# A planned two-layer decoder kernel: wide GpSimd products in quarters, and all orders and PSUM banks planned anew

## Chip, cores and metric

The kernel runs on the 8 cores of one Trainium2 chip. Each core takes one of the 8 prompts and 16 of the 128 decode sequences; the cores do not exchange data. The time is that of the slowest core in one execution, in microseconds (us), and the figure for a kernel is the median of several executions.

## The reference

One inference step of a two-layer trunk on x_prompt (8 x 2048 tokens, width 1024, with 16 learned tokens ahead) and x_sample (128 x 8 tokens, with states).

```python
def _trunk(h, segs, states, p):
    for layer in range(DEPTH):                      # 2 layers
        if layer % 2 == 0:
            mixed, ... = _even_mixer(h, ...)        # SSD heads and RG-LRU channels
        else:
            mixed, ... = _odd_mixer(h, ...)         # GLA heads and HGRN heads
        h = _layer_norm(ALPHA * h + mixed, ...)
        h = _layer_norm(ALPHA * h + jnp.square(jax.nn.relu(h @ w1)) @ w2, ...)
```

The even mixer projects h with w_in_even, runs a causal convolution of width 4 over 20 blocks of 128 channels, the SSD recurrence over 16 heads and a gated linear recurrence over 1024 channels, and projects with w_out_even. The odd mixer projects with w_in_odd, runs 4 GLA heads and 8 HGRN heads (linear attention with decay), and projects with w_out_odd. The MLP has 4096 hidden columns. For the decode tokens the states are read, multiplied by a decay, updated and written back.

## The kernel before

**Passes.** Activations lie with channels on partitions and tokens on the free axis. A core works in 10 passes: passes 0 to 4 are layer 0 on 512, 512, 512, 512 and 144 tokens, passes 5 to 9 are layer 1 on the same blocks. The 144 tokens of passes 4 and 9 are the last 16 of the prompt and the 128 decode tokens (16 sequences of 8). A pass is a mixer, the output projection, a LayerNorm, the MLP and a second LayerNorm. Recurrent states pass from one pass to the next, so the mixer of pass p+1 can run while the MLP of pass p is still going.

**Items.** Each engine's program is a list of items, written kind.index.part; the n-th time a word appears it belongs to the n-th pass that has it. Those that matter here:
- cv, z, s1, s2, s3, gn, rg1, rg2: the even mixer (convolution blocks, gate, SSD, norm, recurrence); c0a to c5: the odd mixer.
- op.0 to op.7: output projection, 16 matmuls each (yT_s by a piece in wm_s).
- lsm, lnAm, lnBm: first LayerNorm, which writes the MLP's input hbm_s; lsf, lnAf, lnBf: the second.
- p1.0 to p1.31: MLP up, 8 matmuls each (hbm_s by a piece in wf_s); ACT takes the relu (rl), and the square is taken on DVE or, for odd ones in passes 0 to 3, on ACT, into hid_s. p2.0 to p2.15: MLP down, 16 matmuls each (hid_s by a piece), the first 8 on the first half of the hidden columns; DVE adds the result to h.
- sv (pass 4), su (pass 9): GpSimd's product of a 2048-column state tile by its decay (tiles h and Sn in pass 4, h and Sng in pass 9). bm, km: GpSimd's masked copies of 2048 columns, tiles Bm and km, which TensorE reads for the state update.

**Orders and banks.** ORDER holds one list for each of pe, act, dve, pool and sp, and each engine runs its list strictly in order; BANKS gives the PSUM bank of each PE item. Both are tables of a planner and are the only thing that sets what runs beside what. An item waits on semaphores for its inputs and, for a bank, for the reader of what stood there.

**Weights.** They come in pieces of 128 x 2048. GpSimd's queue casts each once from fp32 to bf16 into a DRAM buffer (item wc, tile wbf, 126 pieces); SyncE's queue loads pieces from there into two rings, wm_s (5 slots, mixer and output projection) and wf_s (4 slots, MLP). A load waits for the cast of its piece and for the items that used the slot before, and the loads behind it in the queue wait with it.

Of the kernel before, what the change touches and what calls it, by code (L numbers as in the profile page):

```python
# [206 lines left out]
dt.0 dt2.0.t dt2.0.e cv.0 cv.1 cv.2 cv.3 z.0 cv.4 cb.0 cb.1 z.1 cv.5 s1.0.x bt.0 s1.0.g0 s1.1.g0 s1.0.g1 s2.0.u s1.1.g1 s1.2.g1 s1.3.g1 z.2 s2.0.e  # L207
bt.1 cv.6 s3.0.y s3.0.i s1.1.x s1.2.g0 s2.1.e cv.7 s3.1.y s2.1.u s1.3.g0 s1.4.g0 s2.2.e z.3 s1.5.g0 s3.1.i cv.8 s1.6.g0 z.4 s2.3.e s1.2.x cv.9 s3.2.y
s2.2.u s1.4.g1 s3.2.i z.5 s1.5.g1 s1.6.g1 s1.3.x s2.4.e s3.3.y s2.3.u cv.10 s3.3.i s2.5.e z.6 z.7 gn.0 cv.11 s1.4.x s3.4.y s2.4.u rg1.0.g0 s3.4.i
s2.6.e s2.7.e s1.7.g0 cv.12 s1.7.g1 s1.5.x s1.6.x s3.5.y s2.5.u s3.5.i s2.6.u s3.6.i s3.6.y s1.7.x rg1.0.g1 s2.7.u cv.13 rg1.1.g0 s3.7.i s3.7.y cv.14  # L210
rg1.0.i0 rg1.0.r0 rg1.1.g1 rg1.0.r1 gn.1 rg1.0.i1 cv.15 rg1.1.i0 rg1.1.r0 rg1.2.g0 cv.16 rg1.2.g1 cv.17 rg1.1.r1 rg1.1.i1 rg1.2.r0 rg1.2.i0 rg1.3.g0
cv.18 rg1.2.r1 rg1.2.i1 cv.19 rg1.3.g1 rg1.3.i0 rg1.3.r0 rg1.3.r1 rg1.3.i1 op.0 op.1 op.2 op.3 lsm.1.x lsm.0 lsm.1.s lsm.2 lsm.3.s lsm.3.x op.4 lsm.4
dt.0 s2.0.e s2.1.e s2.2.e s2.3.e s1.0.g0 s1.0.g1 s2.4.e dt2.0.t dt2.0.e s2.5.e op.5 lsm.5.s lsm.5.x op.6 lsm.6 op.7 lsm.7.s lsm.7.x s2.6.e cv.0 cv.1
s2.7.e cv.2 cv.3 bt.0 bt.1 cv.4 cb.0 cb.1 s1.1.g1 cv.5 s1.0.x s2.0.u cv.6 s3.0.i s1.1.x s1.1.g0 s3.0.y cv.7 s2.1.u s1.2.g0 cv.8 s3.1.i s1.2.g1 s3.1.y
# [2526 lines left out]
```

## Time and profile before

| | us |
|---|---|
| median of 3 executions | 2782.21 |
| lowest, highest | 2780.43, 2782.24 |
| profiled execution, its own time | 2781.02 |
| its span, slowest core (core 5) | 2778.9 |
| spans of the eight cores | 2764.9 to 2778.9 |
| mean granted TensorE clock, core 5 | 0.934 |

All stretches and rows are of core 5 and count from its span's start. The granted clock is a share of full speed: 1.00 is 2.4 GHz, and 0.5 is 1.2 GHz, the other level; a value between is a mean over time. A matmul's "mean ns" counts its way through the array, which overlaps with the next; busy time divided by the count is what one costs in a dense run.

### The profile page before, as it was taken

Reading aid. Unit: us, or ns where it says so; the run is one execution under the profiler, and the core shown is the slowest. Engines: PE = TensorE matmul, PEld = TensorE weight load, DVE = VectorE, ACT = ScalarE, POOL = GpSimd, SP = SyncE. Lnnn points to the kernel's source line nnn. Section 1 sums busy time; section 2 is a strip of 40 time slices with the busy share of each in tenths; the row PEclk is TensorE's granted clock in tenths of the full one; section 3 lists DMA queues with packets and bytes.
Section 4 is the critical chain, followed back from the end, with each engine's and each line's share of the span. In section 5 each row is a group of like instructions: output and inputs, shape, how many; then the busy total and the mean of one; then the engine's idle time right before and its main releaser. Section 6 shows DMA issues by size and latency. Waiting matters only on the chain.

```text
span 2778.9 us, 51153 instructions; the slowest of 8 cores (2764.9 to 2778.9 us)
## 1 busy us (share of the span) xinstructions
PE 2367.0 (85%) x14844; PEld 1238.4 (45%) x14844; DVE 1828.7 (66%) x3323; ACT 1653.2 (59%) x2931; POOL 783.0 (28%) x896
## 2 busy tenths in 40 slices
PE   3754686998988998958899889999999999978985
PEld 1421242444433453434456645545554555444555
DVE  3785687467664898685777746655676565756673
ACT  2464348444563658532778847865787476856553
POOL 2244134312153225442322210212021110225550
PEclk8877798999999999969999999999999999989998
DMA  9999987888799896666876844353645443668887
GB/s 149 170 141 174 151 138 144 171 170 154 182 217 191 175 202 172 195 168 188 253 184 202 254 144 150 116 167 123 189 131 152 140 132 116 217 216 271 303 289 251
DMA packets 123421, 503.78 MB, mean 181 GB/s; under 512 B 13824, under 2 KB 14352, under 8 KB 113936
## 3 DMA queue, kind: packets, MB, share of 16 engines
q1 hardware_dynamic: 101808, 420.04, 50.4%
q0 software_dynamic: 21344, 80.48, 21.7%
q8 instruction: 129, 2.11, 0.3%
q14 instruction: 140, 1.15, 0.2%
HBM read 535.64 MB, written 111.35 MB: 233 GB/s over the span
## 4 chain that ended last, share of the span: by engine, by line
PE 54%; DVE 16%; DMA 9%; issue 9%; ACT 9%; POOL 2%; DVEq 1%; another core or an unknown queue 0%; ACTq 0%; SPq 0%; POOLq 0%
PE bank L1162 54%; DVE xc L1933 4%; DMA wf_s<-wbf 3%; DMA wm_s<-wbf 3%; ACT L1507 2%; DMA hbx_s<-hsp 2%; DVE xc L1930 1%; DVE h L1933 1%; DVE Sx L1933 1%; DMA wbf<-wts 1%; DVE h L1925 1%; DVE bp L1936 1%; DVEq L708 1%; ACT dec L1509 1%; DVE gs L1933 1%
## 5 line engine op out<-in xcount | busy, mean ns | idle before, releaser
L1162 PE MATMUL bank<-hbx_s,wm_s 128*128 128x512 bf16 (+1 forms) x3040 | 640.0, 362 | 38.7 <-DMA wm_s<-wbf 25.2
L1162 PE MATMUL bank<-hbm_s,wf_s 128*128 128x512 bf16 (+1 forms) x2560 | 512.1, 355 | 28.5 <-DMA wf_s<-wbf 16.2
L1162 PE MATMUL bank<-hid_s,wf_s 128*128 128x512 bf16 (+1 forms) x2560 | 507.8, 353 | 19.0 <-DMA wf_s<-wbf 6.5
L1162 PEld LDWEIGHTS bank<-hbx_s,wm_s 128*128 128x128 bf16 x3040 | 280.8, 101 | 328.1 <-issue 88.7
L1507 ACT ACT_TABLE_LOAD x284 | 364.4, 1283 | 84.9 <-PE bank L1162 35.5
L1162 PEld LDWEIGHTS bank<-hbm_s,wf_s 128*128 128x128 bf16 x2560 | 235.4, 100 | 269.7 <-issue 49.2
L1162 PEld LDWEIGHTS bank<-hid_s,wf_s 128*128 128x128 bf16 x2560 | 232.0, 99 | 259.4 <-issue 39.7
L1162 PE MATMUL bank<-yT_s,wm_s 128*128 128x512 bf16 (+1 forms) x1280 | 249.5, 355 | 35.6 <-POOL yT_s L2346 32.2
L1509 ACT ACTIVATE rl<-bank 128x512 f32<-128x512 f32 (+1 forms) x320 | 168.2, 531 | 187.8 <-PE bank L1162 180.4
L1933 DVE SCALAR_TENSOR_TENSOR h<-h,bank 128x512 f32<-128x512 f32 (+1 forms) x160 | 97.0, 607 | 223.0 <-PE bank L1162 222.3
L1925 DVE TENSOR_TENSOR hid_s<-bank,rl 128x512 bf16<-128x512 f32 (+1 forms) x256 | 148.1, 590 | 134.1 <-ACT rl L1509 126.9
L1933 DVE SCALAR_TENSOR_TENSOR xc<-u,pcol_s,xc 128x512 f32<-128x512 f32 (+2 forms) x288 | 193.1, 671 | 30.9 <-DVE xc L1933 0.7
L1162 PEld LDWEIGHTS bank<-yT_s,wm_s 128*128 128x128 bf16 x1280 | 117.4, 99 | 164.1 <-issue 48.7
L1162 PE MATMUL bank<-wm_s,hbx_s 128*128 128x128 bf16 (+3 forms) x1728 | 142.1, 239 | 3.5 <-DVE hid_s L1925 1.1
L1509 ACT ACTIVATE lnqm<-h 128x512 bf16<-128x512 f32 (+1 forms) x80 | 44.0, 566 | 166.6 <-DVE h L1933 99.3
L2515 POOL CAST ktb<-kf 128x512 bf16<-128x512 f32 (+1 forms) x60 | 37.7, 628 | 337.1 <-DVE kf L1925 293.1
L1162 PEld LDWEIGHTS bank<-wm_s,hbx_s 128*128 128x128 bf16 (+1 forms) x1728 | 122.1, 98 | 19.6 <-issue 7.0
L2509 POOL TENSOR_SCALAR kf<-kf,dcol_s 128x512 f32<-128x512 f32 (+1 forms) x40 | 50.3, 1257 | 250.1 <-ACT lf L1509 249.9
L2346 POOL TENSOR_TENSOR lnxm<-h 128x512 bf16<-128x512 f32 (+1 forms) x40 | 45.9, 1150 | 263.6 <-DVE h L1933 238.3
L2346 POOL TENSOR_TENSOR lnxf<-h 128x512 bf16<-128x512 f32 (+1 forms) x40 | 49.6, 1242 | 173.5 <-DVE h L1933 167.6
L2346 POOL TENSOR_TENSOR kte<-kf,E 128x512 bf16<-128x512 f32 (+1 forms) x72 | 64.1, 897 | 113.5 <-DVE kf L1925 52.8
L1936 DVE TENSOR_TENSOR_SCAN bp<-cm_s,lf 128x512 f32<-128x512 f32 (+1 forms) x60 | 67.3, 1122 | 36.0 <-ACT lf L1509 33.0
(268 smaller groups left out, 4025.5 us busy)
## 6 DMA issues: line engine op xcount, KB each, us to landing
wf_s<-wbf SPq DMA_DIRECT2D x320, 512.0 KB, 5.3
wm_s<-wbf SPq DMA_DIRECT2D x310, 512.0 KB, 6.8
wbf<-wts POOLq DMA_DIRECT2D x126, 512.0 KB, 13.2
h<-hin SPq DMA_DIRECT2D x4, 2048.0 KB, 21.9
hsp<-h SPq DMA_DIRECT2D x4, 2048.0 KB, 9.8
h<-hsp SPq DMA_DIRECT2D x4, 2048.0 KB, 11.2
y_o<-h SPq DMA_DIRECT2D x4, 2048.0 KB, 9.5
h<-st_gh SPq DMA_DIRECT2D x8, 1024.0 KB, 8.4
```

Of the source, the lines that this page charges most:

```text
L708: self.e.wait_ge(sem, v)
L1162: return e.matmul(out, lhsT=lhsT, rhs=rhs, start=start, stop=stop)
L1507: e.preload_act_table_set(TABLES[want])
L1509: return e.activation(out=out, in_=in_, func=func, **kw)
L1925: return e.tensor_tensor(out=out, in0=a, in1=b, op=op)
L1930: return e.tensor_scalar(out=out, in0=a, scalar1=s1, scalar2=s2, op0=op0, op1=op1)
L1933: return e.scalar_tensor_tensor(out=out, in0=a, scalar=s, in1=b, op0=op0, op1=op1)
L1936: return e.tensor_tensor_scan(out=out, data0=d0, data1=d1, initial=init, op0=ALU.mult, op1=ALU.add)
L2346: return e.tensor_tensor(out=out, in0=a, in1=b, op=op)
L2509: e.tensor_scalar(out=kf, in0=kf, scalar1=dc("noml", i - 4), scalar2=dc("oml", i - 4), op0=ALU.mult, op1=ALU.add).then_inc(me, 1)
L2515: e.tensor_copy(out=V["ktb"][:, :], in_=V["kf"][:, :]).then_inc(me, 1)
```

## The change

Two things change. First, the GpSimd products of 2048 columns (sv, su, bm, km; 8 + 16 + 2 + 12 = 38 of them) are each issued as four instructions of 512 columns; only the last one signals.

```diff
                 elif kind == "km":
                     w.wait_ge(*at("act_c2", p, i, "k"))
                     if i > 0:
                         w.wait_ge(*at("pe_su", p, state_units(i - 1)[-1], "d"))
-                    tt(seqs(V["km"][:, :]), V["ktok"][:, 128:256].unsqueeze(1).broadcast_to([128, 16, 128]),
-                       seqm.unsqueeze(2).broadcast_to([128, 16, 128]), ALU.mult).then_inc(me, 1)
+                    for q in range(0, 16, 4):
+                        mul = tt(seqs(V["km"][:, :])[:, q:q + 4, :], V["ktok"][:, 128:256].unsqueeze(1).broadcast_to([128, 4, 128]),
+                                 seqm[:, q:q + 4].unsqueeze(2).broadcast_to([128, 4, 128]), ALU.mult)
+                    mul.then_inc(me, 1)
```

sv, su and bm are changed in the same way (su in quarters of its 8 or 16 state blocks). Second, all five lists of ORDER and the digits of BANKS are new; the items, their waits and their instructions are otherwise the same. ACT's order needs 293 table loads where it needed 284. A line of the pe list, before and now:

```diff
-dt.0 dt2.0.t dt2.0.e cv.0 cv.1 cv.2 cv.3 z.0 cv.4 cb.0 cb.1 z.1 cv.5 s1.0.x bt.0 s1.0.g0 s1.1.g0 s1.0.g1 s2.0.u s1.1.g1 s1.2.g1 s1.3.g1 z.2 s2.0.e
+dt.0 s2.0.e s1.0.g1 s1.1.g1 dt2.0.t dt2.0.e s1.2.g1 s1.0.g0 s2.1.e s2.2.e s2.3.e s1.1.g0 s1.2.g0 cv.0 cv.1 cv.2 cv.3 bt.0 cv.4 bt.1 cv.5 cb.0 cb.1 z.0
...
```

What the tables do is seen in the rows of the engines' programs at three places.

TensorE, in the mixer of pass 1, soon after pass 0's output projection; before (wm_s are mixer pieces, MT, xdte, Btok, CT, Sb and bsp belong to the SSD heads):

```order
L1162 MATMUL bank<-xdte_0_109,Btok_0_97 128x128 x4
L1162 MATMUL bank<-hbx_s,wm_s 128x512 x8
L1162 MATMUL bank<-CT_0_95,Sb_122 128x128 x4
L1162 MATMUL bank<-bsp_88,cb_s 128x512
L1162 MATMUL bank<-cb_s,nbsp_89 128x128 x4
L1162 MATMUL bank<-cb_s 128x512
L1162 MATMUL bank<-hbx_s,wm_s 128x512 x8
L1233 MATMUL bank<-cm_s,xc_0_104 128x128 x4
```

Now, at the same place of that mixer:

```order
L1162 MATMUL bank<-hbm_s,wf_s 128x512 x24
L1162 MATMUL bank<-hbx_s,wm_s 128x512 x16
L1162 MATMUL bank<-hbm_s,wf_s 128x512 x24
L1162 MATMUL bank<-hbx_s,wm_s 128x512 x8
L1233 MATMUL bank<-cm_s,xc_0_103 128x128 x4
L1233 MATMUL bank<-cm_s,xc_0_104 128x128 x4
L1162 MATMUL bank<-bsp_88,cb_s 128x512
L1162 MATMUL bank<-cb_s,nbsp_89 128x128 x4
```

The items of the MLP of pass 0 (hbm_s by wf_s, 24 matmuls are 3 items) now stand between the mixer's; before, the first of them comes behind the recurrence's gates, later in pass 1. From the last op.7 of pass 0 to that of pass 1 TensorE's list holds 16 p1 and 2 p2 items before, and 32 p1 and 8 p2 items now; in the next such section it holds 48 p1 and 28 p2 items before, 32 and 24 now; in the one after, 32 and 18 before, 32 and 16 now.

SyncE's queue, the loads of the same place, before:

```order
L1097 DMA wf_s<-wbf 128x2048
L1097 DMA wm_s<-wbf 128x2048 x22
L1097 DMA wf_s<-wbf 128x2048
L1097 DMA wm_s<-wbf 128x2048 x2
L1097 DMA wf_s<-wbf 128x2048 x7
L1097 DMA wm_s<-wbf 128x2048 x5
```

Now:

```order
L1097 DMA wm_s<-wbf 128x2048 x11
L1097 DMA wf_s<-wbf 128x2048 x2
L1097 DMA wm_s<-wbf 128x2048 x2
L1097 DMA wf_s<-wbf 128x2048
L1097 DMA wm_s<-wbf 128x2048
L1097 DMA wf_s<-wbf 128x2048 x4
L1097 DMA wm_s<-wbf 128x2048
L1097 DMA wf_s<-wbf 128x2048
L1097 DMA wm_s<-wbf 128x2048
```

Loads of MLP pieces (wf_s) now stand among those of pass 1's mixer (wm_s). From the load of pass 0's last output piece to that of pass 1 the queue holds 34 loads before and 47 now; in the next section 78 and 69. In GpSimd's list the casts change place a little: 29 and 30 stand between the LayerNorms of passes 0 and 1, 33 and 30 in the next section.

GpSimd, the start of pass 9's states, before (h and Sng are the state tiles, ktb and kte come from the keys):

```order
L2346 TENSOR_TENSOR h_1_62<-h_1_62,eb_9_233 128x2048
L2346 TENSOR_TENSOR Sng_9_250<-Sng_9_250,eb_9_233 128x2048
L2346 TENSOR_TENSOR km_249<-ktok_241,cb_s 128x2048
L2515 CAST ktb_239<-kf_219 128x144
L2346 TENSOR_TENSOR kte_240<-kf_219,E_9_222 128x16
L2346 TENSOR_TENSOR kte_240<-kf_219,E_9_222 128x128
L2346 TENSOR_TENSOR h_1_62<-h_1_62,eb_9_234 128x2048
```

Now:

```order
L2346 TENSOR_TENSOR km_249<-ktok_241,cb_s 128x512 x4
L2346 TENSOR_TENSOR h_1_62<-h_1_62,eb_9_233 128x512 x4
L2346 TENSOR_TENSOR Sng_9_250<-Sng_9_250,eb_9_233 128x512 x4
L2524 CAST ktb_239<-kf_219 128x144
L2346 TENSOR_TENSOR kte_240<-kf_219,E_9_222 128x16
L2346 TENSOR_TENSOR kte_240<-kf_219,E_9_222 128x128
```

Each wide product is four instructions in a row; no other instruction stands between the quarters of one.

## Rows read from the trace of the kernel before

**Rows 1.** Page, part 1: busy time, share of span, instructions, by engine.

```profile
PE 2367.0 (85%) x14844; PEld 1238.4 (45%) x14844; DVE 1828.7 (66%) x3323; ACT 1653.2 (59%) x2931; POOL 783.0 (28%) x896
```

**Rows 2.** Stretches: PE, PEld, DVE, ACT, POOL busy us; PEclk, DMA share, GB/s.

```profile
0.00:304.00 304.00, 165.59 (x776) 77.25 (x776) 176.76 (x301) 128.90 (x202) 102.84 (x145) 0.80 0.99 159
304.00:551.00 247.00, 185.83 (x885) 83.83 (x886) 180.06 (x300) 139.97 (x220) 90.11 (x116) 0.87 0.84 148
551.00:902.00 351.00, 320.89 (x1595) 148.91 (x1594) 218.64 (x359) 173.63 (x287) 102.19 (x127) 0.97 0.87 184
902.00:1168.00 266.00, 248.05 (x1300) 117.94 (x1298) 218.81 (x360) 172.63 (x277) 92.88 (x113) 0.99 0.78 183
1168.00:1421.00 253.00, 201.02 (x1344) 106.42 (x1343) 171.67 (x444) 124.80 (x309) 90.16 (x146) 0.85 0.74 209
1421.00:1642.00 221.00, 195.11 (x1665) 124.38 (x1665) 150.24 (x312) 170.70 (x327) 41.84 (x41) 0.94 0.70 206
1642.00:2460.00 818.00, 795.26 (x4997) 420.99 (x4995) 517.01 (x862) 564.75 (x939) 132.74 (x122) 1.00 0.47 147
2460.00:2701.00 241.00, 211.50 (x1759) 122.16 (x1757) 162.10 (x291) 150.47 (x292) 127.51 (x81) 0.94 0.86 284
```

**Rows 3.** PE's timeline, op.7 of passes 0 and 1: start, us, what.

```profile
300.15 3.61 PE L1162 MATMUL bank<-yT_s,wm_s 128*128 128x512 bf16 x16
...
546.71 4.48 PE L1162 MATMUL bank<-yT_s,wm_s 128*128 128x512 bf16 x20
```

**Rows 4.** Tile hbm_s, 0 to 560: min/median/max ns, first and last start.

```profile
L1162 PE MATMUL bank<-hbm_s,wf_s x128: 376/379/631, 455.0 to 505.9; 128*128 128x512 bf16 x128
L1509 ACT ACTIVATE hbm_s<-h,pcol_s x8: 707/722/722, 311.3 to 349.7; 128x512 bf16<-128x512 f32 x8
```

**Rows 5.** Groups by form, PE, 1642 to 2460: busy us and mean ns.

```profile
L1162 PE MATMUL bank<-hbm_s,wf_s 128*128 128x512 bf16 x768 | 171.6, 379 | 1.1 <-DMA wf_s<-wbf 0.9 <-DVE hid_s L1925 0.2
```

**Rows 6.** Groups by form, DVE, 356 to 551.

```profile
L1933 DVE SCALAR_TENSOR_TENSOR h<-h,bank 128x512 f32<-128x512 f32 x9 | 6.2, 687 | 22.9 <-PE bank L1162 22.9
L1925 DVE TENSOR_TENSOR hid_s<-bank,rl 128x512 bf16<-128x512 f32 x8 | 5.5, 690 | 4.6 <-ACT rl L1509 4.6
```

**Rows 7.** Table of stretches, 345 to 457.

```profile
345.00:457.00 112.00, 85.09 (x464) 40.69 (x464) 92.71 (x168) 63.62 (x99) 40.41 (x55) 0.88 0.80 137
```

**Rows 8.** DMA queues, 304 to 551: packets, MB, share of 16 engines.

```profile
q0 software_dynamic: 4752, 17.83, 54.2%
q1 hardware_dynamic: 5076, 18.48, 29.7%
```

**Rows 9.** The chain that ended last: start, us, what.

```profile
682.23 16.58 DMA wf_s<-wbf
833.43 25.69 DMA wf_s<-wbf
```

**Rows 10.** Groups by form, POOL, whole span.

```profile
L2346 POOL TENSOR_TENSOR kte<-kf,E 128x512 bf16<-128x512 f32 x48 | 55.8, 1163 | 109.8 <-DVE kf L1925 52.4 <-ACT E L1509 33.2 <-PE bank L1162 14.3
L2346 POOL TENSOR_TENSOR km<-ktok,cb_s 128x2048 bf16<-128x2048 bf16 x12 | 43.4, 3621 | 24.8 <-PE bank L1162 21.9 <-ACT ktok L1512 2.9
```

**Rows 11.** Tile kf, 2460 to 2701: duration min/median/max.

```profile
L1925 DVE TENSOR_TENSOR kf<-kf,E x12: 290/1514/3705, 2465.9 to 2670.6; 128x144 f32<-128x144 f32 x12
```

**Rows 12.** Groups by form, DVE, 2460 to 2701.

```profile
L1925 DVE TENSOR_TENSOR kf<-kf,E 128x144 f32<-128x144 f32 x12 | 20.8, 1737 | 1.6 <-ACT E L1509 1.1 <-ACT kf L1512 0.4
L1933 DVE SCALAR_TENSOR_TENSOR qt<-qf,E 128x144 bf16<-128x144 f32 x8 | 11.3, 1417 | 0.3
```

**Rows 13.** Tile xc, DVE, 1168 to 1370: duration min/median/max.

```profile
L1933 DVE SCALAR_TENSOR_TENSOR xc<-u,pcol_s,xc x95: 233/350/3910, 1171.4 to 1370.0; 128x16 f32<-128x16 f32 x48, 128x128 f32<-128x128 f32 x47
```

**Rows 14.** Page, part 5: the costliest groups.

```profile
L1507 ACT ACT_TABLE_LOAD x284 | 364.4, 1283 | 84.9 <-PE bank L1162 35.5
```

**Rows 15.** DMA issues, 0 to 460: size, median us from issue to landing.

```profile
wf_s<-wbf SPq DMA_DIRECT2D x5, 512.0 KB, 32.6
```

**Rows 16.** Groups by form, ACT, 304 to 551.

```profile
L1509 ACT ACTIVATE rl<-bank 128x512 f32<-128x512 f32 x16 | 9.0, 589 | 1.7 <-PE bank L1162 1.7
```

More of the change, by code:

```diff
@@ L211 @@
[L211 to L214, printed above, removed]
@@ L424 @@
[L424 to L426 removed]
+ld.0 s2.0.b0 dt.0.d dt.0.te s2.0.eb s1.0.d1 dt2.0.e dt2.0.t s1.0.d0 s2.1.eb cv.0 cv.1 sl.0 cv.2 cv.3 sl.1 bt.0 cv.4 sl.2 bt.1 sl.3 cv.5 cb.0 sl.4 cb.1
@@ new lines @@
+rg1.2.e1 rg1.1.i1 rg1.1.l1 cv.19 p1.30 rg1.1.w rg1.1.q0 rg1.2.r1 p1.31.r rg1.2.q1 p1.31.s rg1.2.i0 rg1.2.r0 rg1.2.i1 rg1.2.l1 rg1.1.l0 rg1.2.w
+rg1.1.w0 rg1.2.q0 lsf.0 rg1.3.i1 rg1.3.r1 rg1.3.i0 rg1.3.q1 lsf.1 rg1.3.r0 lsf.2 rg1.3.e1 rg1.3.l1 rg1.2.l0 rg1.3.w rg1.2.w0 rg1.3.q0 rg1.2.e0
+rg1.3.l0 lsf.3 rg1.3.w0 rg1.3.e0 lsf.4 lsf.5 lsm.0 lsm.1 lsm.2 lsm.3 lr.0 lsm.4 c0a.0.e lsf.6 c0a.0.l lsm.5 c1.0.l c3.0.b0 c1.0.e1 c1.0.e2 lsf.7
+c0a.1.e lsm.6 c0a.1.l lnAf.0.t lsm.7 c0a.0.k c0a.2.e c1.1.l c0a.2.l c0a.0.q c1.1.e2 lnAf.0.e c0b.0.v c2.0 c1.1.e1 c0b.0.t0 c0a.3.e c0a.1.q c0a.3.l
@@ new lines @@
+cv.14 gn.1.y gn.1.y0 gn.1.y1 cv.15 rg2.1.g0 cv.16 p2.7 gn.1.y2 rg2.0.g1 rg2.1.g1 cv.17 rg2.0.c1 p1.16 rg2.1.c1 rg2.0.c0 p1.18 rg2.2.g0 rg2.2.g1
+rg2.1.c0 p1.20 rg2.2.c1 cv.18 cv.19 rg2.2.c0 rg2.3.g0 rg2.3.g1 rg2.3.c0 p1.22 rg2.3.c1 p1.24 op.0 op.1 op.2 op.3 op.4 p1.26 dt.0.tl p1.28 p1.30
+dt.0.dx op.5 op.6 op.7 p2.8 lnBm.0.d lnAm.0 lnBm.1.d lnBm.2.d lnBm.3.d lnBm.4.d lnBm.0.m lnBm.1.m lnBm.2.m lnBm.3.m lnBm.4.m lnBm.5.d lnBm.6.d
+lnBm.7.d lnBm.5.m lnBm.6.m lnBm.7.m cv.0 p2.9 p2.10 cv.1 sl.0 p2.11 cv.2 sl.1 cv.3 sl.2 cv.4 sl.3 p2.12 cv.5 sl.4 s1.0.m1 sl.5 s1.0.m0 p2.13 s1.0.xe
@@ new lines @@
+wf.14 wm.16 si.9 wf.15 wm.17 so.8 wf.16 wm.18 wf.17 si.10 wf.18 wm.19 so.9 wf.19 wf.20 si.11 wf.21 wf.22 wf.23 wm.20 wm.21 wf.24 so.10 wm.22 wm.23
+wm.24 si.12 so.11 wf.25 wf.26 wm.25 si.13 wf.27 wm.26 wf.28 wm.27 wf.29 wm.28 wf.30 wm.29 so.12 wf.31 so.13 si.14 wf.0 si.15 wf.1 wf.2 wm.30 fo.0 wf.3
+so.14 wm.31 wm.32 so.15 wm.33 wm.34 wm.35 hs.0 wf.4 wf.5 wf.6 wf.7 wf.8 wf.9 wf.10 wf.11 wf.12 wf.13 wf.14 wf.15 wf.16 wf.17 wf.18 wf.19 wf.20 wf.21
+wf.22 wf.23 wf.24 wf.25 wf.26 wf.27 wf.28 wf.29 wf.30 wf.31 hs.0
@@ L2481, in pool_program @@
                     c = 1 + (8 * (i % 2) if u < 4 else 0)
-                    tt(o, o, V["eb"][u % 2][:, c:c + m].unsqueeze(2).broadcast_to([128, m, 2048 // m]), ALU.mult).then_inc(me, 1)
+                    for q in range(0, m, m // 4):
+                        scale = V["eb"][u % 2][:, c + q:c + q + m // 4].unsqueeze(2).broadcast_to([128, m // 4, 2048 // m])
+                        mul = tt(o[:, q:q + m // 4, :], o[:, q:q + m // 4, :], scale, ALU.mult)
+                    mul.then_inc(me, 1)
                 elif kind == "bm":
@@ L2488, in pool_program @@
                         w.wait_ge(sem["hbx"], 16 * (p + 1))
-                    tt(seqs(V["Bm"][:, :]), V["Btok"][i][:, 128:256].unsqueeze(1).broadcast_to([128, 16, 128]),
-                       seqm.unsqueeze(2).broadcast_to([128, 16, 128]), ALU.mult).then_inc(me, 1)
+                    for q in range(0, 16, 4):
+                        mul = tt(seqs(V["Bm"][:, :])[:, q:q + 4, :], V["Btok"][i][:, 128:256].unsqueeze(1).broadcast_to([128, 4, 128]),
+                                 seqm[:, q:q + 4].unsqueeze(2).broadcast_to([128, 4, 128]), ALU.mult)
+                    mul.then_inc(me, 1)
                 elif kind == "km":
@@ L2494, in pool_program @@
                         w.wait_ge(*at("pe_su", p, state_units(i - 1)[-1], "d"))
-                    tt(seqs(V["km"][:, :]), V["ktok"][:, 128:256].unsqueeze(1).broadcast_to([128, 16, 128]),
-                       seqm.unsqueeze(2).broadcast_to([128, 16, 128]), ALU.mult).then_inc(me, 1)
+                    for q in range(0, 16, 4):
+                        mul = tt(seqs(V["km"][:, :])[:, q:q + 4, :], V["ktok"][:, 128:256].unsqueeze(1).broadcast_to([128, 4, 128]),
+                                 seqm[:, q:q + 4].unsqueeze(2).broadcast_to([128, 4, 128]), ALU.mult)
+                    mul.then_inc(me, 1)
                 elif kind in ("lsm", "lsf"):
```

741 lines of the change are left out of this document (366 added, 375 removed), and 30 rows, old and new, of the table BANKS.

## The prediction

> **What bounds the kernel now.** I read the page's totals first, then a table of stretches, then single places. TensorE is busy 85% of the span, DVE 66% [rows 1]; so the time is TensorE's work plus its gaps plus what its clock takes. The table of stretches [rows 2] cuts the span at the last output projection of a pass ("op.7"): 304 (pass 0) and 551 (pass 1) [rows 3], 902 (pass 2), and in the same way 1168, 1421, 1642, 2460 and 2701 for passes 3, 4, 5, 8 and 9. Four kinds of stretch show:
> - 0 to 304: DMA share 0.99. The bf16 copies of the weights are being made here, and TensorE (165.6 us busy) waits for them or for the first pass's chain.
> - 304 to 551: TensorE idles 247.0 - 185.8 = 61.2 us, and the granted clock is 0.87, between its levels of 2.4 and 1.2 GHz, so about 26% of the time (64 us) is at 1.2. DVE is busy 180.1 us (73%).
> - 551 to 1168 and 1642 to 2460: TensorE is busy 91%, 93% and 97%. Little can be saved without taking matmuls out.
> - 1168 to 1421 (pass 4) and 2460 to 2701 (pass 9): small tiles, gaps of 52 and 29.5 us, clock 0.85 and 0.94.
>
> The place that matters is the second. The normalized input of pass 0's MLP is complete in SBUF at 350 us (the last of eight writes starts at 349.7), yet the first matmul that reads it starts at 455.0 [rows 4]. For 105 us TensorE has matmuls ready and no instruction for them in its order.
>
> **What the change does there.** Counted in TensorE's rows between op.7 of pass 0 and op.7 of pass 1: before 16 items of p1 and 2 of p2 of pass 0's MLP, that is 16x8 + 2x16 = 160 matmuls; now 32 of p1 and 8 of p2, 384. The 224 more come out of the next stretch (832 before, 640 now, 192 fewer) and the one after (544, now 512). One such matmul costs 171.6/768 = 0.223 us in a dense stretch [rows 5]. So 224x0.223 = 50 us of work move into a stretch with 61 us of gaps; 43 us leave 551 to 902 and 7 us leave 902 to 1168. Nothing new has to be ready: in the new order the first p1 item has the same mixer items of pass 1 ahead of it that TensorE had behind it at about 355 us, after the 350 us of [rows 4].
>
> **The sum, stretch by stretch.**
> - 0 to 304: same casts, in nearly the same order; 0, within 5 either way.
> - 304 to 551 gets longer, since DVE gets 8 more products for p1 and 6 additions for p2: 8x0.69 + 6x0.687 = 9.6 us [rows 6]. DVE runs at 82% in 902 to 1168 [rows 2]; at that rate it costs 12 us. Lower bound 0 (DVE has 67 us free), upper bound 50 (TensorE's added work all in series). I take 12, because in 345 to 457 DVE is the busier engine (92.7 us against 85.1 of 112, [rows 7]) and the matmuls fit between its results.
> - 551 to 902 loses 43 us of TensorE work. Its load on the others: DVE 218.6 us, and about 3 more (16 more instructions of a LayerNorm, 12 fewer of the MLP) in 351 - 43 = 308 us is 72%, under the 82% already seen. DMA: 0.87x351 = 305 us of share now, with 9 loads fewer and 3 casts fewer to be made in it. A load takes about 2 us of share and a cast 4.3 (0.297x247/36 and 0.542x247/31, [rows 8]), so 305 - 31 = 274 in 308, 0.89. That is near full, and the chain of waits shows landings of up to 16.6 and 25.7 us in this stretch [rows 9]; so I count 33 of the 43. Bounds 15 and 47 (43/0.914).
> - 902 to 1168: 7 us of TensorE work and 13 of DVE fewer; I take -5, bounds 0 and -10.
> - Pass 4 and pass 9 have the GpSimd products of 2048 columns, each 3.6 us [rows 10]: 10 and 28. The same DVE product kf*E with 144 columns takes 0.29 us at its least and 3.71 at its most [rows 11], which is one GpSimd product more; its mean is 1.74 and that of qt 1.42 [rows 12], so 12x1.45 + 8x1.13 = 26 us of DVE time are no arithmetic. In quarters the wait is at most a fourth, so some 20 us of DVE time go. But DVE is busy 67% there and TensorE's gaps are 29.5 us in all; I count 6 (0 to -20). For pass 4, where the greatest value of an xc step is 3.91 us against 0.35 at the median [rows 13], 4 (0 to -10).
> - The price of quarters: 114 more GpSimd instructions. No row shows a quarter. From below 0; from above, a product with 512 columns of fp32 takes 1.163 us against 3.621/4 = 0.905 [rows 10], 38x4x0.258 = 39 us on GpSimd, which is busy 127.5 of 241 us in pass 9. I take it as hidden.
> - ACT gets 9 more table loads (293 for 284), 9x1.283 = 11.5 us [rows 14]. ACT is busy 57% and 49% of the first two stretches after 304; hidden. If its cover were gone, up to 11.5.
> - 1421 to 2460: same items in other places, TensorE busy 88% and 97%; 0, within 8.
>
> The sum is +12 - 33 - 5 - 4 - 6 = -36. The profiled execution took 2781.0 us (span 2778.9), 1.2 below the median of 2782.2, so 2745 in that execution and **2746** as a median. The new plan's banks cost nothing of themselves.
>
> DVE's stretched kf is a row; the Trainium skill's SBUF page ("SBUF — State Buffer", "Who interferes with whom") says that GpSimd and a DVE instruction with two SBUF inputs take a shared pair of ports by an exclusive lock, for the whole instruction, and that the second to start blocks fully. By this rule the saving is the same 20 us of DVE time, but four short holds can also be interleaved with DVE's, which is the fourth rival.
>
> **Rivals.**
> 1. *The other plans gain too*, about 2716. Pass 4's stretch has 52 us of gaps and a clock of 0.85 (30% of 253 us, 76 us, at 1.2 GHz). If the new order closes half the gaps and half the slow time with it (26 + about 4), 30 us more go. For it: nothing in the stretch is saturated (DVE 68%, DMA 0.74). Against: the MLP items available there are the same 32 and 16 as before.
> 2. *DMA sets the pace from 304 on*, about 2770. Loads in the stretch go from 34 to 47 and casts from 29 to 30: 207 + 27 + 4 = 238 us of share. At the present share of 0.84 this takes 283 us, +36 in place of +12. For it: loads of MLP pieces up to 460 us took 32.6 us at the median to land [rows 15]. Against: the share was 0.99 before 304, so 0.84 is no limit.
> 3. *Slower: the filler stands in front of the mixer*, about 2797. Engines run in order. If each MLP item delays the small mixer items that DVE's chain waits for by its whole length, TensorE's 50 us come in series, and with them ACT's 16 relus and 8 squares, 24x0.59 = 14 us [rows 16]: +64 in place of +12. From +54 on in that stretch the kernel is slower by 0.2%. For it: each engine runs strictly by its row, and a mixer's chain crosses all four. Against: the stretch has 61 us of gaps, and a p1 item is 8x0.223 = 1.8 us.
> 4. *Quarters cost more than they give*, about 2758. If three times in each of 28 products a DVE instruction of 0.69 us gets in, GpSimd has 58 us more, 185 of 241, and TensorE's waits for its results grow: +6 in place of -6. By the SBUF page's rule this interleaving is possible; no row here shows it.
> 5. *No change*: what I gain is given back in 902 to 2460 by an order that is worse there; it takes 36 us, over 1644 us.
>
> **Chances.** My forecast 0.48, rival 1 0.15, rival 2 0.15, rival 3 0.10, rival 4 0.04, rival 5 0.08. A measurement of this kernel tells about 0.2% (5.6 us) from no change. Faster by more: 0.48 + 0.15 + 0.15 + 0.03 = 0.81; same 0.08; slower 0.11. The range from 2712 to 2783 takes in all but rival 3 and the outer ends of rivals 1 and 5.
>
> **What would show it.** First MLP matmul of pass 0 at about 355 us (not 455); op.7 of pass 1 at 551 + 12 = 563, of pass 2 at 881, of pass 3 at 1142; the clock of 304 to 563 over 0.93 and TensorE's gaps under 30 us; DVE's kf of 144 columns at or under 0.7 us on the mean; 1642 to 2460 (now some 40 us earlier) still 818 us long within 8. I am wrong if op.7 of pass 1 comes after 600, if the casts lag so that loads are waited for, or if 1168 to 2460 lengthens.

## The result and the profile after

The changed kernel took 2688.9 us (median of 4 runs, 2683.1 to 2693.7) beside 2782.2 (2780.4 to 2792.2) before: ratio 0.966, 95% interval 0.963 to 0.969. I had forecast 2746 and a range from 2712: the result lies 23 us under the range's lower end; the sign was right, the size was not. In some executions the cores of one die show a lower granted clock and the time is some per cent longer; all times, ratios and lengths here are of executions and cores without it. The page of the profiled execution (2687.3 us; engine, busy us, share of the span, instructions), which answers to [rows 1]:

```profile
span 2685.7 us, 50997 instructions; the slowest of 8 cores (2664.3 to 2685.7 us)
PE 2332.4 (87%) x14594; PEld 1243.8 (46%) x14844; DVE 1793.2 (67%) x3323; ACT 1665.2 (62%) x2940; POOL 794.7 (30%) x1010
```

250 of 14844 matmul records are missing on this core (core 2), so I read core 5, whose records are whole and which was also the page's core before. The same cuts, at op.7 of passes 0 to 5, 8 and 9, against [rows 2] (columns: stretch and its length, busy us of PE, PEld, DVE, ACT, POOL, granted clock, DMA share, GB/s):

```profile
0.00:292.00 292.00, 168.40 (x791) 77.14 (x791) 179.67 (x301) 126.35 (x200) 100.59 (x143) 0.81 1.00 161
292.00:557.00 265.00, 220.77 (x1098) 103.22 (x1097) 188.54 (x314) 155.24 (x246) 89.64 (x117) 0.92 0.92 171
557.00:848.00 291.00, 274.08 (x1414) 130.25 (x1413) 223.18 (x365) 180.41 (x288) 104.30 (x125) 0.98 0.88 194
848.00:1101.00 253.00, 242.07 (x1289) 116.44 (x1286) 208.11 (x356) 163.41 (x275) 93.31 (x123) 0.99 0.90 197
1101.00:1324.00 223.00, 187.41 (x1307) 100.37 (x1306) 156.45 (x428) 124.01 (x295) 90.38 (x169) 0.90 0.81 234
1324.00:1529.00 205.00, 188.99 (x1670) 122.75 (x1668) 151.45 (x311) 168.11 (x327) 38.54 (x41) 0.99 0.68 222
1529.00:2337.00 808.00, 796.62 (x5001) 421.30 (x4998) 517.63 (x862) 560.95 (x937) 130.70 (x123) 1.00 0.47 149
2337.00:2594.00 257.00, 217.01 (x1764) 125.79 (x1762) 143.19 (x304) 165.60 (x308) 140.68 (x165) 0.93 0.83 270
2594.00:2670.00 76.00, 42.45 (x527) 37.07 (x526) 26.03 (x86) 21.25 (x67) 2.75 (x5) 0.85 0.69 230
```

The lengths beside the forecast's, in us:

```
ends at op.7 of pass     0    1    2    3    4    5   6-8    9  end    sum
before                 304  247  351  266  253  221   818  241   78   2779
forecast               304  259  318  261  249  221   818  235   78   2743
after                  292  265  291  253  223  205   808  257   76   2670
```

Core 5 gains 109 us and the median core 105, but the metric is the slowest core, and the cores lie further apart than before (spans 2664 to 2686, before 2765 to 2779), so 93 are left. TensorE does the same 14844 matmuls in 2338 us of busy time for 2367, and its gaps sum to 332 us for 412.

The first matmul of pass 0's MLP, and op.7 of pass 0 (start, us), against [rows 3, 4]:

```profile
L1162 PE MATMUL bank<-hbm_s,wf_s x256: 376/379/634, 339.5 to 544.4; 128*128 128x512 bf16 x128
```

```profile
288.00 3.61 PE L1162 MATMUL bank<-yT_s,wm_s 128*128 128x512 bf16 x16
```

The first of these matmuls starts at 339.5 in place of 455.0, and 256 of them instead of 128 have started by 544.4.

### The profile page after: what moved, and what is told of

The parts are those of the page before. It is cut to its first block, busy times and chain, and to the rows that moved or that the text cites. A ratio compares the mean times of both kernels' runs of the same rounds, so it can differ in the third digit from the quotient of the medians.

```text
span 2685.7 us, 50997 instructions; the slowest of 8 cores (2664.3 to 2685.7 us)
## 1 busy us (share of the span) xinstructions
PE 2332.4 (87%) x14594; PEld 1243.8 (46%) x14844; DVE 1793.2 (67%) x3323; ACT 1665.2 (62%) x2940; POOL 794.7 (30%) x1010
## 4 chain that ended last, share of the span: by engine, by line
PE 53%; DVE 12%; ACT 11%; issue 10%; DMA 9%; POOL 3%; another core or an unknown queue 1%; DVEq 1%; ACTq 0%; POOLq 0%; SPq 0%
PE bank L1162 53%; DMA wm_s<-wbf 3%; ACT L1507 3%; DVE xc L1933 2%; DMA wf_s<-wbf 2%; DVE h L1933 2%; DMA wbf<-wts 1%; DVE h L1925 1%; DMA hbx_s<-hsp 1%; DVE bp L1936 1%; ACT CB L1509 1%; DVE xc L1930 1%; POOL Y L2346 1%; DMA hsp<-h 1%
## 5 line engine op out<-in xcount | busy, mean ns | idle before, releaser
L1162 PE MATMUL bank<-hbx_s,wm_s 128*128 128x512 bf16 (+1 forms) x2954 | 624.6, 359 | 36.6 <-DMA wm_s<-wbf 11.0
L1162 PE MATMUL bank<-hid_s,wf_s 128*128 128x512 bf16 (+1 forms) x2507 | 496.1, 350 | 18.3 <-DMA wf_s<-wbf 9.2
L1933 DVE SCALAR_TENSOR_TENSOR xc<-u,pcol_s,xc 128x512 f32<-128x512 f32 (+2 forms) x288 | 180.7, 627 | 31.5 <-DVE xc L1933 0.9
L2379 POOL DMA_DIRECT2D wbf<-wts x126 | 69.3, 554 | 102.6 <-DMA wbf<-wts 74.2
L1930 DVE TENSOR_SCALAR xc<-u,pcol_s 128x512 f32<-128x512 f32 (+1 forms) x96 | 62.0, 646 | 44.5 <-ACT u L1512 23.0
```

The lines of the kernel that those rows point to most:

```text
L1162: return e.matmul(out, lhsT=lhsT, rhs=rhs, start=start, stop=stop)
L1930: return e.tensor_scalar(out=out, in0=a, scalar1=s1, scalar2=s2, op0=op0, op1=op1)
L1933: return e.scalar_tensor_tensor(out=out, in0=a, scalar=s, in1=b, op0=op0, op1=op1)
L2379: e.dma_start(out=wbf[piece], in_=wts[piece]).then_inc(sem["wc%d" % (number % NCAST)], 16)
```

## The experiments

Eighteen kernels. Ratios are of runs beside the kernel before on the same chip; the changed kernel itself stands at 0.966. Beside them stand the lengths in us of the stretches between the op.7 of the passes: the end of that item is taken as the median over the six cores whose matmul records are whole (for e16 over cores 0, 1 and 3). The last length runs to the end of ScalarE's last instruction. Old plan and new plan are the tables before and after; a joint is the place where a kernel passes from one plan to the other.

```
length up to op.7 of pass     0    1    2    3    4    5    6    7    8    9  end | ratio, 95% interval
before                      305  246  351  265  252  220  286  253  277  243   75 | 1
after                       292  265  289  254  226  206  267  272  268  255   74 | 0.966 (0.963-0.969)
e1_new_plan_whole           292  264  293  254  225  207  267  273  268  254   74 | 0.965 (0.964-0.967)
e2_old_plan_quarters        305  246  352  265  251  218  286  251  277  244   74 | 0.999 (0.998-1.001)
e3_new_then_old             290  264  289  281  252  220  287  251  279  245   74 | 0.987 (0.985-0.989)
e4_old_then_new             306  246  353  279  224  207  267  272  269  253   74 | 0.991 (0.989-0.992)
e5_new_mixer_old_mlp        289  264  371  281  227  207  267  276  269  253   72 | 1.002 (1.000-1.004)
e6_old_mixer_new_mlp        300  298  346  265  249  218  286  251  280  241   77 | 1.016 (1.014-1.017)
e7_new_old_pass9            289  264  292  253  226  204  267  274  269  242   77 | 0.962 (0.960-0.963)
e8_new_warm                 289  265  291  254  227  205  267  273  268  255   75 | 0.965 (0.964-0.966)
e9_new_banks_redealt        293  264  294  255  230  205  267  274  268  254   74 | 0.965 (0.961-0.969)
e10_new_second_half_late    289  265  365  256  230  207  267  275  267  253   73 | 0.991 (0.988-0.994)
e11_old_warm                306  249  354  266  257  216  286  251  277  239   77 | 1.002 (0.999-1.005)
e12_best_warm               292  266  291  255  226  207  267  273  268  240   75 | 0.961 (0.958-0.965)
e13_new_mixer_old_mlp3      293  270  291  254  266  220  267  276  268  254   73 | 0.984 (0.983-0.986)
e14_old_mixer_new_mlp3      306  251  352  281  275  255  286  251  282  242   76 | 1.032 (1.030-1.034)
e15_old_thinned             304  246  339  267  251  217  286  250  278  243   76 | 0.996 (0.995-0.998)
e16_new_thinned             292  266  293  253  224  206  267  276  268  256   72 | 0.966 (0.964-0.968)
e17_old_thin_loads          304  247  338  266  251  220  286  251  277  240   77 | 0.997 (0.995-0.998)
e18_old_thin_all            303  246  337  265  253  220  286  253  277  239   77 | 0.994 (0.992-0.996)
```

### Quarters and tables apart

e1 has the new tables with the products undivided, e2 the old tables with quarters:

```diff
-                    for q in range(0, 16, 4):
-                        mul = tt(seqs(V["km"][:, :])[:, q:q + 4, :], V["ktok"][:, 128:256].unsqueeze(1).broadcast_to([128, 4, 128]),
-                                 seqm[:, q:q + 4].unsqueeze(2).broadcast_to([128, 4, 128]), ALU.mult)
-                    mul.then_inc(me, 1)
+                    tt(seqs(V["km"][:, :]), V["ktok"][:, 128:256].unsqueeze(1).broadcast_to([128, 16, 128]),
+                       seqm.unsqueeze(2).broadcast_to([128, 16, 128]), ALU.mult).then_inc(me, 1)
```

> The new orders and banks with GpSimd's 38 products of 2048 columns undivided, as before the change. Theory: the quarters save DVE's stall in passes 4 and 9 (my prediction counted 10 us for both), so undoing them gives 2689 + 10 = 2699. Rival: the quarters are what lengthened the stretch of pass 9 (241 us before, 257 after), so undoing them gives 2689 - 16 = 2673. Second rival: they hardly matter, 2689 within 5.

> The old orders and banks, with GpSimd's 38 wide products in quarters: the other half of the change alone. Theory (quarters save stall): 2782 - 10 = 2772. Rival (they lengthen pass 9's stretch by 16): 2798. Second rival (no effect without an order made for them): 2782 within 5.

With either plan, quarters or none is the same time within the intervals: the tables are the gain. What the quarters do is seen in e2, pass 9's stretch, core 5, beside [rows 2] and [rows 12]:

```profile
2461.00:2704.00 243.00, 210.46 (x1755) 121.63 (x1754) 136.56 (x291) 150.14 (x291) 140.19 (x165) 0.94 0.83 282
```

```profile
L1924 DVE TENSOR_TENSOR kf<-kf,E 128x144 f32<-128x144 f32 x12 | 8.8, 730 | 1.6 <-ACT E L1508 1.2 <-ACT kf L1511 0.4
L1932 DVE SCALAR_TENSOR_TENSOR qt<-qf,E 128x144 bf16<-128x144 f32 x8 | 5.2, 654 | 0.3
```

DVE's busy time falls from 162.1 to 136.6, GpSimd's rises from 127.5 to 140.2, TensorE's stays (211.5, 210.5), and the length does not fall (241, 243). The stall was real, and its 25 us of DVE time were not on the path.

### Where the tables gain: plans joined

e3 runs the new tables up to op.7 of pass 2 and the old ones after it, e4 the reverse. TensorE's list at the joint, the new plan (-) and e3 (+), cut short:

```diff
 lsm.1.x s1.0.g0 op.7
-lsm.2 lsm.3.s lsm.3.x lsm.5.x s1.0.g1 lsm.4 lsm.5.s s1.1.g1
+lsm.3.x lsm.2 lsm.3.s lsm.4 lsm.5.s cv.0 lsm.5.x lsm.7.x
...
```

> The new orders and banks up to the last output projection of pass 2, from there the old orders (products in quarters throughout). On core 5, at equal matmul work done, the new kernel was 64 us ahead of the old one there, and 109 us at the end. Theory (each part of the plan gains where it stands, the two add): 2782 - 64 = 2718, and the stretches from pass 3 on as long as before (266, 253, 221, 818, 241 us). Rival (the later gain is a consequence of the early one, as the casts and loads are further ahead): 2690 to 2700.

> The complement: old orders up to the last output projection of pass 2, new ones after it (products in quarters throughout). Theory (parts add): what is left of the whole gain of 93 us, some 30 to 45 us, so 2737 to 2752; stretches after pass 2 as in the new kernel (253, 223, 205, 808, 257 us). Rival (the later gain needs the early one): 2775 to 2785.

Away from the joint each stretch is, within 2 to 3 us, as long as in the plan that it comes from, whatever ran before it. The joint costs 16 us (281 for 265) in e3 and 25 (279 for 254) in e4; without it the two parts are the some 55 and 50 us by which the changed kernel's own stretches up to and after that item are shorter, together the 105 of the whole. So the gain is a sum of local ones, not a lead that is carried on. My figures had the joint at nothing: it is 16 of the 28 us by which e3's ratio falls short of its figure, and more than all of what e4's does.

### MLP work and mixer order apart

e5 takes the new plan and puts the MLP items of passes 0 and 1 where the old one had them; e6 the reverse. TensorE's list around the first MLP item, after (-) and e5 (+), lines cut out between:

```diff
-s1.0.x cb.1 cv.7 s2.0.u s1.1.x s3.0.i s2.1.u z.0 s3.1.i s3.0.y p1.0 s3.1.y p1.1 p1.2 p1.3 z.1
...
+gn.1 rg1.1.g1 cv.16 rg1.0.r1 rg1.0.i1 rg1.1.r0 rg1.1.i0 rg1.2.g0 cv.17 rg1.1.r1 p1.0 rg1.1.i1 p1.1 rg1.2.g1
...
```

> New plan, but the MLP items of passes 0 and 1 (with their loads and LayerNorms) put back to where the old plan had them relative to the mixer: 16 items of p1 and 2 of p2 before the last output projection of pass 1 (new: 32 and 8). The order from pass 3 on is the new one; banks dealt again in the old way for the order. Theory F (the gain of the first three passes comes from the MLP work moved forward, as my prediction counted): most of the 58 us up to the last output projection of pass 2 are lost, 2730 to 2747, that projection at 890 to 905 us. Rival M (the gain is in the new order of the mixer's own items): 2689 to 2705, projection at 850 to 865.

> The complement: old plan, but the MLP items of passes 0 and 1 moved forward to where the new plan has them relative to the mixer (32 items of p1 and 8 of p2 before the last output projection of pass 1). Theory F: this alone gives what my prediction counted for it, 31 to 58 us: 2724 to 2751. Rival M, or the rival of my prediction by which filler stands in front of the mixer in series: 2782 or more, up to 2800.

Both mixtures give up the whole gain: e6 is slower than the kernel before, and e5 takes the same time, its interval reaching down to 1.000. With the new mixer order the stretch of pass 1 is 265 us with the early MLP work and 264 without (those of passes 2 and 3 grow from 289 to 371 and from 254 to 281); with the old one it grows from 246 to 298, by all of the 50 us that my sum had for that work. e10 takes the new plan and moves one block, p2.2 to p2.7 and p1.16 to p1.31 of pass 0, behind op.7 of pass 1 (banks dealt anew):

```diff
-rg1.2.r0 p1.16 p1.17 rg1.2.r1 rg1.2.i1 p1.18 p1.19 p1.20 p1.21 cv.18 rg1.3.g0
+rg1.2.r0 rg1.2.r1 rg1.2.i1 cv.18 rg1.3.g0
...
```

> The new plan with one thing put back: p2.2 to p2.7 and p1.16 to p1.31 of pass 0 stand behind the last output projection of pass 1 instead of ahead of it (as in the old plan: 16 items of p1 and 2 of p2 ahead), with their loads, relus and additions; what follows of pass 0's and the start of pass 1's MLP moves by up to 45 us with them. Theory S (in the new order this work filled waits): the projection comes no earlier than 530 us and mostly at 550 or more, though 224 matmuls are gone, and the stretch after it is 43 us or more longer: 2689 + 30 to 50 = 2719 to 2739. Rival P (work ahead of the projection delays it by its length, as my third rival had it): the projection at 505 to 515, the next stretch 43 to 50 longer, 2685 to 2700 in all.

Stretches of passes 1 and 2 in e10, core 5:

```profile
290.00:554.00 264.00, 183.05 (x880) 83.00 (x878) 185.88 (x300) 143.62 (x222) 91.95 (x117) 0.83 0.82 144
554.00:918.00 364.00, 329.12 (x1646) 153.84 (x1644) 230.32 (x378) 195.43 (x315) 101.79 (x126) 0.96 0.77 178
```

218 matmuls fewer leave the first stretch as it was (264 for 265): its gaps grow from 44 to 81 us and the clock falls from 0.92 to 0.83. They lengthen the next by 73 us, more than the 55 us by which its busy time grows. The placing in e5, e6, e10, e13 and e14 is mine, not a planner's, so these are prices of a misfit, an upper bound.

Four of these kernels change more than the MLP items. Comparing the lists shows that in e5, e6, e10 and e14 the mixer's own items are shuffled a little too, from pass 0 on: on TensorE 187 of 1522 items of e10 stand elsewhere among each other, by 1.6 places on average and at most 6 (e5 138, e6 193, e14 301, at most 10; on ScalarE up to 35). Between the two plans it is 1385 items, by 5.9 on average. What the small shuffles cost is not shown; so "mixer order kept" holds nearly, and strictly only for e13 below, where no mixer item changes its place among the others on TensorE, DVE, ScalarE or GpSimd (its banks are dealt anew as well, which e9 shows to cost nothing in the new plan).

e13 and e14 do with pass 3's MLP what e5 and e6 do with pass 0's and 1's; after (-) and e13 (+), cut short:

```diff
-s1.2.g1 s3.2.i p1.0 s3.1.y s1.2.g0 p1.1 p1.2 p1.3 p1.4 sv.4.e sv.5.e p1.5
+sv.4.e sv.5.e s2.3.e s1.2.x s1.3.x s1.3.g0 s1.3.g1 cv.8 p1.0 s2.2.u s3.2.y p1.1
...
```

> The new plan, with only the MLP items of pass 3 (and their loads and LayerNorm) put back to where the old plan had them among the mixer's items of pass 4; no other item changes its place among its own kind, banks dealt by the simple rule. Theory F (pass 4's 26 us come from where the filler stands): the stretch of pass 4, 226 us, becomes 250 or more, 2710 to 2725. Rival M (they come from the mixer's own order): 226 to 232.

> The complement: the old plan, with the MLP items of pass 3 where the new plan has them among pass 4's mixer items. Theory F: the stretch of pass 4, 252 us, becomes 226 to 235. Rival M: it stays 252. Third possibility, as in passes 0 and 1 (each order fits only its own filler): it becomes longer, 260 to 290, and so does that of the complement.

The third possibility of e14's expectation: in e13 the stretch of pass 4 goes from 226 to 266 us and the next from 206 to 220; in e14 that of pass 4 goes from 252 to 275, with 35 us more in the stretch behind and 16 in the one ahead. Pass 4's 26 us are given by neither half alone; e13, which moves nothing but MLP items and their loads and LayerNorm, loses more than all of them. The stretch in e13, core 5, against 223 us after:

```profile
1108.00:1375.00 267.00, 206.61 (x1314) 107.81 (x1311) 151.38 (x428) 122.88 (x293) 90.98 (x169) 0.84 0.70 199
```

### What the moved matmuls cost

e15 and e16 leave 202 of these matmuls out, in the old and in the new plan, so that part of pass 0's hidden sums is missing (first part of the diff, for p1, 7 of 8; p2 in the same way, 15 of 16). e17 also loads only an eighth of the 14 pieces that they read (second part), and e18 also does the work behind them on 32 of 512 columns (third part):

```diff
-                    for k in range(8):
+                    first = 7 if p == 0 and i >= 16 else 0
+                    for k in range(first, 8):
...
+                    c = 1792 if kind == "wf" and p == 0 and 10 <= i < 24 else 0
+                    e.dma_start(out=ring[g % depth][:, c:2048], in_=wbf[piece][:, c:2048]).then_inc(sem["%s%d" % (kind, g % depth)], 16)
...
+                    m = 32 if p == 0 and i >= 16 else n
```

> The old plan with 202 matmuls of pass 0's MLP left out: of each item p1.16 to p1.31 only the last of 8 is left, of p2.2 to p2.7 only the last of 16 (that part of the hidden layer's sums is missing). All of them stand in the stretch of 551 to 902 us. At 0.223 us each they are 45 us. Theory A (my conversion): that stretch shrinks by 0.77 x 45 = 35 us. Theory B (TensorE's work counts in full and a little over): by 45 to 55. Theory C (what is on the path there are loads and DVE): by under 20.

> The same 202 matmuls left out of the new plan, where they stand in the stretch of 292 to 557 us. Theory S (they fill waits of the mixer's chain): the stretch is as long as before within 5, 2689 - 5 = 2684 to 2689 in all. Rival P (they stand in series): 35 to 45 us shorter, 2645 to 2655.

> The old plan with the same 202 matmuls of pass 0's MLP left out, and of the 14 weight pieces that they read (512 KB each) only the last eighth loaded, which the matmuls that are left read. The thinned matmuls alone gave 12 us (stretch 351 to 339). Theory L (loads are the second limit there): the 16 us of waits for loads go too, stretch 320 to 328, 2760 to 2765 in all. Rival E (what holds it is the chain through ScalarE and DVE): stretch 335 to 339, 2772 to 2776.

> As the run before, and the relus and squares of p1.16 to p1.31 and the additions of p2.2 to p2.7 on 32 of 512 columns (the rest of them left out): nearly nothing of these items is left. Theory W (the items cost their place as a whole: matmuls, loads and 38 instructions of 0.6 to 0.7 us on ScalarE and DVE together): stretch 295 to 310, near the 289 of the new plan, 2735 to 2750 in all. Rival M (the mixer's order of pass 2 makes the difference): 320 or more, 2760 or more.

The old plan's stretch of pass 2, in e15 and e18, core 5:

```profile
550.00:888.00 338.00, 287.63 (x1392) 132.12 (x1391) 219.42 (x359) 172.00 (x287) 99.87 (x127) 0.93 0.87 190
```

```profile
549.00:886.00 337.00, 287.36 (x1393) 131.58 (x1392) 211.94 (x359) 163.60 (x287) 101.83 (x127) 0.93 0.84 176
```

351 becomes 339, 338, 337. Where TensorE was busy 91% of the time, 33 us less of it bought 12, and loads, relus and additions together 2 more: gaps took the place (from 30 to 50 us), and the clock fell from 0.97 to 0.93. Waits for DVE that had been covered are among the gaps, by e15's waits of TensorE there (us in total, times, longest); before, those for CT were 0.5 us and the other two did not show:

```profile
PE bank L1162 <- DVE h L1935: 7.3, 2, 5.8
PE bank L1162 <- DVE CT L1935: 5.1, 2, 3.9
PE bank L1233 <- DVE xc L1935: 4.0, 2, 3.3
```

The new plan's stretch is 289. So of its 60 us at most 14 are what the moved items cost in their old place, as long as the order around them stays. e16 (ratio 0.966, 0.964 to 0.968) shows the other side; core 1:

```profile
293.00:561.00 268.00, 186.84 (x898) 85.34 (x897) 191.15 (x315) 155.07 (x246) 89.82 (x117) 0.84 0.91 171
561.00:852.00 291.00, 273.33 (x1411) 129.66 (x1410) 222.79 (x365) 180.52 (x287) 104.41 (x125) 0.98 0.87 192
```

Nothing is shorter (core 1 has 265 and 291 us in the changed kernel): in the new plan that work costs no time where it stands. Part of what the old stretch waits for is named by TensorE's waits in it, before (551 to 902) and after (557 to 848), core 5 (us in total, times, longest):

```profile
PE bank L1162 <- DMA wm_s<-wbf: 9.9, 3, 4.2
PE bank L1162 <- DMA wf_s<-wbf: 7.6, 4, 3.0
```

```profile
PE bank L1162 <- ACT lnqf L1509: 7.5, 3, 6.3
PE bank L1162 <- DMA wm_s<-wbf: 3.3, 1, 3.3
```

Waits for loads fall from 17.5 to 3.3 us. Loading an eighth of 14 pieces did not remove them in the old plan: 12.6 us are left in e17, and in e18

```profile
PE bank L1163 <- DMA wm_s<-wbf: 8.7, 5, 4.4
PE bank L1163 <- DMA wf_s<-wbf: 7.8, 3, 3.0
```

16.5. So the bytes of these loads are not what is waited for; that it is the order of the loads is argued, not shown.

### Banks and clock

e9 deals 1658 of the 1926 digits of BANKS anew; e8, e11 and e12 put matmuls on constants into TensorE's waits, WARM being a table of their number by item:

```diff
                     claim(b)
+                for _ in range(WARM.get("%s.%d.%d.%s" % (kind, p, i, part), 0)):
+                    w.wait_ge(sem["cb"], 16)
+                    mm(PS[b][:, :], identb, cb[:, CB["mneg"]:CB["mneg"] + 512], True, True)
```

> The new orders with every PSUM bank dealt again by a simple rule (the bank that has been free longest), so that 1658 of the 1926 bank numbers differ. Theory (the orders are the change, the banks cost or give nothing): 2689 within 5. Rival (the banks are part of the gain): 2700 or more. It is also the control of the two experiments whose banks were dealt in this way.

> The new plan, with 320 extra matmuls of 512 columns on constants in 54 places where TensorE waited 1 us or longer on every core (from 60 us on), written to the bank that the next item has claimed anyway and overwritten by it. They fill at most 90% of such a wait at 1.2 GHz. Theory C (the granted clock is low because TensorE idles, and slow matmuls cost time on the path): mean clock from 0.945 to 0.96 or more, TensorE's busy time without the extra matmuls down, 2660 to 2680. Rival 1 (the clock rises, but the time does not, as what waits is not on TensorE): 2689 within 5. Rival 2 (the extra matmuls delay the real ones): 2695 to 2720.

> The old plan with 377 extra matmuls in 68 places where TensorE waited 1 us or longer on every core, as in the run of the new plan with extra matmuls. Theory C (the old plan lost 29 us of TensorE's busy time to the lower clock, and that was time of the path): 2782 - 15 to 29 = 2753 to 2767. Rival (the clock is only a sign of the waits; in the new plan the extra matmuls gave 5 us): 2775 to 2782.

The first stretch of e8 and pass 4's of e11, core 5:

```profile
0.00:287.00 287.00, 195.11 (x930) 88.14 (x930) 177.47 (x301) 126.70 (x199) 101.07 (x143) 0.91 0.99 163
```

```profile
1172.00:1429.00 257.00, 214.60 (x1404) 110.70 (x1402) 168.25 (x444) 124.42 (x308) 90.87 (x146) 0.89 0.71 206
```

Dealing the banks anew changes nothing. The clock rises (0.81 to 0.91 in the new plan's first stretch, and 0.85 to 0.89 in the old plan's pass 4, [rows 2]'s fifth row; mean over the cores of the old plan from 0.93 to 0.95), and the time does not fall: 0.965 beside 0.966, and 1.002. So in these two plans filling the waits does not buy the low clock's time back. Whether the low clock costs nothing, or the extra matmuls take what it gives back (e11's pass 4 grew from 252 to 257 us), these runs do not separate.

### A version that beats both

The new plan's stretches are longer in passes 1 and 7 too (265 for 246, 272 for 253), where the neighbours' are shorter by more; the loss that nothing beside it makes good is pass 9 (255 for 243). e7 returns to the old tables at op.7 of pass 8; e12 adds the extra matmuls.

```diff
 op.5 op.6 op.7 c0a.0.gk c0a.1.gk c0a.2.gk
-lsm.1.x c0a.3.gk c0a.0.k c0b.0.v0 c0a.0.q lsm.3.x
+c0a.3.gk c0b.0.v0 c0b.0.g0 c0b.0.g1 c0a.0.k c0a.0.q
...
```

> The new plan up to the last output projection of pass 8, from there the old order and banks (quarters kept). The stretch of pass 9 took 255 us in the new plan and 243 in the old one. Theory (that stretch's order is worse in the new plan, by itself): 2689 - 12 = 2677. Rival (the new plan has only moved work across the cut): 2689 within 5.

> The new plan with the old order of pass 9, and with 303 extra matmuls in 62 places where TensorE waited 0.8 us or longer: the two that gave something, together. Theory (they add, 12 and 5 us): 2670. Rival (no sum, as the extra matmuls bring nothing beyond noise): 2675.

e7 takes 2673.8 us, ratio 0.962 (0.960 to 0.963): about 0.4% under the changed kernel. Its interval overlaps the changed kernel's own (0.963 to 0.969) by a little and lies clear of e1's and e8's. e12 is the same, 0.961; in both the stretch of pass 9 is back at 242 and 240 us, so the extra matmuls add nothing here either.

## Why the prediction was wrong

- **What bounds the kernel: half right.** The idle TensorE of pass 1 was where work could go. But I read 551 to 1168 as full ("busy 91%: little can be saved without taking matmuls out"). e15 took matmuls out and little was saved; the new order took out only those moved and saved 60. This is the step that failed first.
- **0 to 304, 0 within 5: measured -12**, outside its bounds. The new order of pass 0 was taken as worth nothing, as were all the others.
- **304 to 551, +12: measured +18**, so that with the 12 before it op.7 of pass 1 is 6 later. op.7 of pass 1 was forecast at 563 and came at 557, the first MLP matmul at 339 for 355. Gaps under 30 and a clock over 0.93 did not come: 44 us and 0.92. The mechanism is shown (e16: the work costs nothing there), and so is my third rival's price, in another plan: with nearly the old mixer order (e6) the stretch grows by 52 us, as if the work stood in series.
- **551 to 902, -33: measured -60.** I discounted 43 us of moved work because DMA was near full. The discount was no help, nor the work: in its old place it was worth 12 to 14 us. The other 46 come with the order of what stayed, which my sum had at zero. That order alone does not give them either: e5 has nearly the new mixer order with the old places of the MLP items, and 371 us.
- **902 to 1168, -5: measured -13**, outside its bounds of 0 to -10.
- **Pass 4, -4 for the quarters: measured -30, none of it from them** (e1: 225 without, 226 with). My first rival had the place and the kind (half the gaps and half the slow time, 2716). Gaps fell by a third, 52 to 36, and TensorE's busy time by 14 (37 matmuls fewer, clock 0.90 for 0.85); its "against", that the same MLP items stand there, was no argument, since e13 and e14 change 23 to 40 us with the same items.
- **Pass 9, -6 for the quarters: measured +16.** The stall of DVE went as said (kf 413 ns on the mean, after). The Trainium skill's SBUF page ("SBUF — State Buffer", "Who interferes with whom") states that the port pair which GpSimd shares with DVE is an exclusive lock, and that a DVE instruction with two SBUF inputs contends with a GpSimd instruction that reads SBUF. The trace agrees with it: beside quarters, kf went from 1737 to 730 ns (e2). The time for it was the error: DVE's 25 us had no one waiting, and the new order of this pass is 12 us worse (e7).
- **Quarters' price hidden: right**, 12.7 us more on GpSimd in pass 9 (e2) at the same time; my fourth rival's +6 does not show either (0.999). **Banks at nothing: right** (e9). **Table loads hidden: not tested** by a run; ACT's busy time rose by 12 us, 1653 to 1665.
- **1421 to 2460, 0 within 8: measured -26**, 16 in pass 5 and 10 in passes 6 to 8, outside its bounds.

In one sentence: I priced a plan by the work that crosses the cuts, and took all other changes of order as zero, when they were most of it. What in the new order does it stays open: the joined plans (e3, e4) place the gain by stretch, and e13 shows that in pass 4 the MLP items' new places are needed for it; that filler and mixer order work only as a pair is what the other mixtures point to, with placings of mine and small shuffles in them, and no run names the items.

## What to carry to other kernels

A busy share of 91% does not say that the matmuls set the pace. Before crediting moved work with its length, time the kernel without it in both places: here it was worth 12 us of 45 in the one and 0 in the other. When all orders are new, cut both plans at the same item and compare stretch by stretch; join the better ones, and expect 15 to 25 us at a joint inside a busy pass (at op.7 of pass 8 there was none).

## What the runs showed of the hardware

A GpSimd product of 2048 bf16 columns took 3.62 us whole; a quarter of it takes

```profile
L2346 POOL TENSOR_TENSOR km<-ktok,cb_s 128x512 bf16<-128x512 bf16 x48 | 49.7, 1066 | 27.1 <-PE bank L1162 21.0 <-ACT ktok L1512 6.1
```

1.07 us, so 4.26 for four, 18% more (core 5, after). DVE's kf of 144 columns took 1737 ns on the mean beside whole products and 730 beside quarters (e2).

TensorE's granted clock followed its idle time in both directions: extra matmuls in its waits raised it (0.81 to 0.91 in e8's first stretch), matmuls left out lowered it (0.97 to 0.93 in e15's pass 2). The time did not follow it: with the higher clock it stayed (0.965), and with the lower one it fell a little (0.996).
